# Reordering VectorE and ScalarE in the last two steps of an attention loop: maxima, slab remainders and GELU

## The diff under test

On ScalarE the square of GELU moves from the end of step 5 to step 6, behind the copy of attention's third pair (`take_pair`). GELU's tanh moves behind step 6's call of `exps(7)`, still ahead of `loop_hi(3)`. On VectorE steps 6 and 7 are written out: `loop_lo(1)` comes ahead of `pair_lo(2)`, the maxima of step 7 ahead of `pair_lo(2)`, `loop_lo(2)` and GELU's inner product, and GELU's last product goes from before `normalise(7)` to behind `loop_lo(3)`. The operations and their sizes are the same.

```diff
--- before.py, ScalarE
+++ after.py, ScalarE
                 for n in range(8):
                     if n % 2 == 0 and n:
                         take_pair(n // 2 - 1)
+                    if n == 6:
+                        act.wait_ge(y_rd.s, y_rd(l, 4))
+                        A_(sq[:, 4:8, :], sq[:, 0:4, :], ACT.Square, scale=float(np.sqrt(0.044715))).then_inc(ge_sq.s, 1)
                     act.wait_ge(pt_ps.s, pt_ps(l, n + 1))
...
                     if n == 6:
                         loop_hi(2)
-                        act.wait_ge(ge_in.s, ge_in(l, 1))
-                        A_(sq[:, 4:8, :], sq[:, 4:8, :], ACT.Tanh, scale=float(np.sqrt(2.0 / np.pi)))\
-                            .then_inc(ge_th.s, 1)
...
                     if n + 1 < 8:
                         exps(n + 1)
...
                     if n == 5:
                         loop_hi(1)
-                        act.wait_ge(y_rd.s, y_rd(l, 4))
-                        A_(sq[:, 4:8, :], sq[:, 0:4, :], ACT.Square, scale=float(np.sqrt(0.044715))).then_inc(ge_sq.s, 1)
                     if n == 6:
+                        act.wait_ge(ge_in.s, ge_in(l, 1))
+                        A_(sq[:, 4:8, :], sq[:, 4:8, :], ACT.Tanh, scale=float(np.sqrt(2.0 / np.pi)))\
+                            .then_inc(ge_th.s, 1)
                         loop_hi(3)
```

```diff
--- before.py, VectorE
+++ after.py, VectorE
-                for n in range(8):
+                for n in range(6):
                     h = HALF_IN.get(n)
                     maxima(n)
                     if h:
                         rotate(h)
-                    if n == 7:
-                        dve.wait_ge(ge_th.s, ge_th(l, 1))
-                        stt(y_, g_, 1.0, y_, ALU.add, ALU.mult).then_inc(of_ok.s, 1)
                     normalise(n)
...
-                    if n == 5:
-                        dve.wait_ge(rh_ok.s, rh_ok(l, 1))
-                        tt(r_lo, rr, r_hi, ALU.subtract).then_inc(rl_ok.s, 1)
-                        y_take(dve, l, 3, stt)
-                        loop_lo(0)
-                    if n == 6:
-                        loop_lo(1)
-                        dve.wait_ge(ge_sq.s, ge_sq(l, 1))
-                        stt(g_, g_, 1.0, y_, ALU.add, ALU.mult).then_inc(ge_in.s, 1)
-                        loop_lo(2)
-                    if n == 7:
-                        loop_lo(3)
+                dve.wait_ge(rh_ok.s, rh_ok(l, 1))
+                tt(r_lo, rr, r_hi, ALU.subtract).then_inc(rl_ok.s, 1)
+                y_take(dve, l, 3, stt)
+                loop_lo(0)
+                maxima(6)
+                normalise(6)
+                loop_lo(1)
+                maxima(7)
+                pair_lo(2)
+                loop_lo(2)
+                dve.wait_ge(ge_sq.s, ge_sq(l, 1))
+                stt(g_, g_, 1.0, y_, ALU.add, ALU.mult).then_inc(ge_in.s, 1)
+                normalise(7)
+                loop_lo(3)
+                dve.wait_ge(ge_th.s, ge_th(l, 1))
+                stt(y_, g_, 1.0, y_, ALU.add, ALU.mult).then_inc(of_ok.s, 1)
                 dve.wait_ge(uh_ok.s, uh_ok(l, 1))
                 tt(u_lo[:, :, :], y_, u_hi[:, :, :], ALU.subtract).then_inc(ul_ok.s, 1)
```

## The program it belongs to

```python
for l in range(2):
    h = rms_norm(x, norm1_g[l]);  z = h @ w_in[l]
    ...
    o_a = softmax(q @ k.T * 96 ** -0.5, causal) @ v      # 8 heads, 256 tokens
    o_b = gla_mixer(...)                                 # gated linear attention, 512 wide
    y = gelu(state_space(su));  o_c = y * sigmoid(y @ w_glu + b_glu)
    g = sigmoid(gates + gate_b[l])                       # 3 x 1024
    merged = g[0]*(o_a @ w_br_mla) + g[1]*(o_b @ w_br_gla) + g[2]*(o_c @ w_br_s5)
    x = x + merged @ w_out[l]
    x = x + square(relu(rms_norm(x, norm2_g[l]) @ w_ff1[l])) @ w_ff2[l]
```

## Where the time went without the edit

| | before |
|---|---|
| time, median of 3 | 1516.0 us (1514.16 to 1517.07) |
| profiled execution, its time / its span | 1514.68 us / 1512.9 us |
| granted TensorE clock | 0.997 |
| PE busy | 1473.8 us (97%) |
| VectorE / ScalarE / GpSimd busy | 757.3 (50%) / 700.2 (46%) / 862.9 us (57%) |
| chain that ended last: PE / ACT / issue / POOL / DVE | 84% / 5% / 4% / 3% / 2% |

### One profiled run, no edit

How to read it: one execution, slowest core, us unless ns; L and a number is a source line. 1 busy time by engine, 2 the same in 40 slices (tenths; PEclk the granted TensorE clock), 3 DMA queues, 4 the chain that set the end, 5 groups by cost and what they waited for, 6 DMA issues and landing times.

```text
span 1512.9 us, 24205 instructions
## 1 busy us (share of the span) xinstructions
PE 1473.8 (97%) x9871; PEld 1314.2 (87%) x9871; DVE 757.3 (50%) x1419; ACT 700.2 (46%) x1024; POOL 862.9 (57%) x364
## 2 busy tenths in 40 slices
PE   7999999999999999999999999999999999899998
PEld 7977778988998897777898889889999989799997
DVE  5978877422112697886742221229993454221112
ACT  5644224554444564422555444454445645643444
POOL 5710000878888671000087878868885536688886
PEclk9999999999999999999999999999999999999999
DMA  6633334656666563334455577646664433466654
GB/s 198 173 95 84 98 99 140 194 156 189 187 182 187 157 167 88 90 93 110 138 187 170 183 216 232 189 143 189 183 188 121 131 111 112 140 182 187 188 182 139
DMA packets 321555, 234.48 MB, mean 155 GB/s; under 512 B 9446, under 2 KB 304901, under 8 KB 321444
## 3 DMA queue, kind: packets, MB, share of 16 engines
q1 hardware_dynamic: 321444, 232.93, 52.4%
HBM read 231.82 MB, written 1.09 MB: 154 GB/s over the span
## 4 chain that ended last, share of the span: by engine, by line
PE 84%; ACT 5%; issue 4%; POOL 3%; DVE 2%; DMA 1%; SPq 0%; DVEq 0%; ACTq 0%; POOLq 0%
PE ps L691 20%; PE ps L2007 13%; PE ps L1077 7%; PE ps L1078 7%; PE ps L1079 7%; PE ps L1987 6%; PE ps L1988 6%; PE ps L1989 6%; POOL w_lo L1305 3%; DMA raw<-in_w_in_dram 1%; PE ps L1152 1%; PE ps L1189 1%; PE ps L2127 1%; PE ps L2141 1%; PE ps L2108 1%
## 5 line engine op out<-in xcount | busy, mean ns | idle before, releaser
L1305 POOL TENSOR_TENSOR w_lo<-raw,w_hi 128x1024 fp32r<-128x1024 f32 (+1 forms) x206 | 491.0, 2395 | 495.1 <-ACT w_hi L1339 494.5
L759 POOL TENSOR_TENSOR w_lo<-raw,w_hi 128x1024 fp32r<-128x1024 f32 x154 | 371.6, 2420 | 144.4 <-ACT w_hi L781 142.9
L1339 ACT ACTIVATE w_hi<-raw 128x1024 fp32r<-128x1024 f32 (+1 forms) x206 | 217.3, 1058 | 211.7 <-PE ps L691 94.6
L1077 PE MATMUL ps<-h_hi,w_hi 128*128 128x256 f32 x864 | 246.4, 285 | 1.6 <-DVE h_lo L942 1.2
L1078 PE MATMUL ps<-h_lo,w_hi 128*128 128x256 f32 x864 | 244.3, 283 | 0.0
L1079 PE MATMUL ps<-h_hi,w_lo 128*128 128x256 f32 x864 | 244.2, 283 | 0.0
L1987 PE MATMUL ps<-h_hi,w_hi 128*128 128x256 f32 (+1 forms) x816 | 232.5, 285 | 3.5 <-DVE h_lo L1609 2.0
L1988 PE MATMUL ps<-h_lo,w_hi 128*128 128x256 f32 (+1 forms) x816 | 230.7, 283 | 0.0
L1989 PE MATMUL ps<-h_hi,w_lo 128*128 128x256 f32 (+1 forms) x816 | 230.5, 282 | 0.0
L781 ACT ACTIVATE w_hi<-raw 128x1024 fp32r<-128x1024 f32 x154 | 162.0, 1058 | 141.5 <-PE ps L1079 79.6
L2007 PE MATMUL ps<-hN,raw 128*128 128x256 f32 x768 | 174.9, 383 | 0.0
(11 more groups left out here) (334 smaller groups left out, 2457.9 us busy)
## 6 DMA issues: line engine op xcount, KB each, us to landing
raw<-in_w_in_dram SPq DMA_DIRECT2D x160, 512.0 KB, 3.8
raw<-in_w_ff_dram SPq DMA_DIRECT2D x128, 512.0 KB, 4.0
raw<-in_w_ffn_in_dram SPq DMA_DIRECT2D x44, 512.0 KB, 3.8
raw<-in_w_ffn_out_dram SPq DMA_DIRECT2D x22, 512.0 KB, 3.4
raw<-in_w_out_dram SPq DMA_DIRECT2D x16, 512.0 KB, 3.3
raw<-in_w_br_gla_dram SPq DMA_DIRECT2D x8, 512.0 KB, 3.4
raw<-in_w_br_mla_dram SPq DMA_DIRECT2D x8, 512.0 KB, 4.0
raw<-in_w_br_s_dram SPq DMA_DIRECT2D x8, 512.0 KB, 3.5
```

Of the source, the lines that this page charges most:

```text
L759: nc.gpsimd.tensor_tensor(out=w_lo[(NS * L + i) % RING][:, 0:kt * n], in0=raw[(NS * L + i) % RING][:, 0:kt * n], in1=w_hi[(NS * L + i) % R ...
L1077: MM(out, w[0], x[0], start=first_k, stop=False, skip_group_check=skip)
L1305: nc.gpsimd.tensor_tensor(out=w_lo[(NS * l + i) % RING][:, 0:kt * n], in0=raw[(NS * l + i) % RING][:, 0:kt * n], in1=w_hi[(NS * l + i) % R ...
L1339: A_(w_hi[(NS * l + i) % RING][:, 0:kt * n], raw[(NS * l + i) % RING][:, 0:kt * n], ACT.Copy)\
```

## On the chip

Run time stayed within half a per cent, down by 0.15%.

| | before | after |
|---|---|---|
| time, median of 22 runs each | 1514.36 us (1513.13 to 1517.07) | 1512.72 us (1511.84 to 1514.38) |
| ratio, with its 95% interval | | 0.9985 (0.9979 to 0.9992) |
| profiled execution, its span | 1512.9 us | 1511.3 us |
| granted TensorE clock | 0.997 | 0.997 |
| PE busy | 1473.8 us | 1472.1 us |

The kernel is faster by 1.6 us by the medians; the interval, taken on 1514.36 us, is 1.2 to 3.2 us. The three runs that were known before had a median of 1516.0 us, 1.6 us over the median of all 22 that they are part of: a median of three is uncertain by as much as the change is worth. The runs bound the gain only roughly (the ratio itself stands for 2.3 us), so its parts are sized in the traces.

What follows compares the result with a forecast made beforehand. TensorE was taken to bound the kernel. Of 1.8 us gained per layer, 1.1 us return as a new wait and 0.7 us are kept; 2 x 0.7 = 1.4 us off 1516.0 us gives 1514.6 us, range 1512.4 to 1516.8.

Steps and rivals of the forecast that it cites:

- What bounds the kernel: Steps 6 and 7, both layers: TensorE bounds, losing time only before the second slab (0.67 us) and the third (1.13 us).
- The maxima: Step 7 on VectorE: the last maxima begin near 248.46, not 251.25, and the exponentials are ready near 251.0.
- the first term of the sum: Third gated-linear-attention slab, each layer: TensorE would start it 1.8 us earlier than 253.72.
- the second term: First GLU slab, each layer: GELU's late last product delays the remainders to near 260.9, so 1.1 us return as a wait.
- The sum: Whole kernel: 0.7 us kept per layer, 2 x 0.7 = 1.4 us, and 1516.0 - 1.4 = 1514.6 us.
- Faster or no difference: Whole kernel's time: chance 0.18 for faster by over 0.2%, 0.77 for within 0.2%.
- The feared way to a slower kernel: GELU's last product falls 1.5 us further back, GLU starts 0.8 us later per layer: 1517.6 us; slower by over 0.2%: 0.05.

## Afterwards

### Why the prediction was right in its mechanism and short in its sum

**Main cause.** The kernel became 1.6 us faster because TensorE lost two waits per layer, for a slab remainder and for the last exponentials, which brought the third slab of the gated-linear-attention branch 2.13 us forward; a new wait of 1.28 us before the first GLU slab took more than half of it back. 2.13 - 1.28 = 0.85 us per layer, and 1.70 us in two layers. The new wait comes from program order on VectorE: GELU's last product stood behind the fourth slab's remainder. With that product put ahead of the remainder and nothing else altered, no idle time was left there and the stretch was 2.11 us shorter than before in each layer (1510.71 us, median of 5, against 1515.36 us, median of 21 runs of the kernel before taken beside them).

**What bounds the kernel.** The prediction said that TensorE bounds this stretch and loses time there only at the two waits. The two waits went and TensorE came forward with them, but "only" was not right. A third gap, 0.69 us for ScalarE's copy of transposed probabilities (at 257.94 before), is in every kernel alike and was never touched. And the first GLU matmul of the kernel before was already held by VectorE's chain for up to 0.18 us, which its row doesn't show: it starts 0.30 us behind the matmul ahead of it, against 0.12 us within a slab, and 1.32 us after its slab's remainder begins, as it does after the change, where it plainly waits. In the Trainium skill, "Perfetto Trace Analysis", section "Optimization Strategies", the advice is to speed up the engines that TensorE idles for; here that advice needs a second look, as the same engines then made TensorE idle at the next place.

**The maxima.** They were to start as soon as the last scores are there, with the exponentials ready before the second slab ends. Right: the third slab started with no idle time before it.

**The gain on the way, the first term of the sum.** The prediction took 0.67 + 1.13 = 1.8 us, the idle times beside the two rows. Measured from the start of the last scores to the start of the third slab: 253.72 - 247.43 = 6.29 us before and 252.39 - 248.23 = 4.16 us after, so 2.13 us. This term was mis-sized: the idle time that a row shows is counted from the modelled end of the matmul before it. The four scores matmuls stand with 1.03 us, until 248.46 before, and the next one started at 249.12: 0.67 us of idle. With no wait, after the change, the next one started 0.68 us after the scores' start, 0.35 us before their modelled end. From the scores to the small attention product behind the second slab it took 252.15 - 247.43 = 4.72 us before and 252.02 - 248.23 = 3.79 us after, so the first wait cost 0.93 us and not 0.67. From there to the third slab it took 1.57 us before and 0.37 us after: the second wait cost 1.20 us and not 1.13.

**What is handed back, the second term.** The prediction had the chain of GELU's product, its rounding and the remainders end near 260.9, TensorE done near 259.7 and a wait of 1.1 us, though these two figures give 1.2; measured 1.28 us. The chain ended where it was forecast: counted on the time axis of the kernel before, GLU started at 261.61 - 0.80 = 260.81. The wait is larger as TensorE arrived earlier than forecast, by what the first term lacked.

**The sum.** This is the step that failed, by size: 0.7 us kept per layer and 1.4 us in all were forecast, taken off 1516.0 us; 0.85 and 1.70 us were measured, off 1514.36 us. What is kept hangs only on where GLU starts, and both ends were read roughly: 261.5 for its start before, which was 261.66, and 260.9 for after, which was 260.81. The prediction's two figures give 0.6 us and its sum says 0.7, so 0.15 us of the 0.85 were missed. The larger miss is the starting level, 1.6 us, which came from a median of three runs.

**Faster or no difference.** The prediction put 0.77 on a time within 0.2% and 0.18 on a gain above that. The gain is indeed below 0.2% by the medians (0.11%) and by the ratio (0.15%), but it is a gain: the interval, 0.9979 to 0.9992, leaves no room for no difference. The forecast time doesn't show it, as 1514.6 us is no less than the 1514.36 us that the kernel before takes. It was 1.9 us above the 1512.72 us measured, of which 1.6 us is the level and 0.3 us the gain that was summed too small.

**The feared way to a slower kernel.** It was the same chain, ending 1.5 us later than worked out, for a kernel slower by 0.8 us per layer. It didn't happen: the chain ended within 0.1 us of where it was put. With only the maxima, tanh and GELU's last product moved, and the older order of slab remainder and attention pair kept, the chain ended 0.14 us later than with the whole change, and the kernel was still faster than before (ratio 0.9987, 0.9978 to 0.9996).

### What to carry to other kernels

Before moving work forward for one consumer, follow what it pushes back until its own consumer: here a product left for last cost 1.26 us per layer at a place that showed no wait before, and swapping two instructions gave that back. Size a wait of TensorE from start to start against a case without it, not by the idle time beside the row. Parts of a reordering that share an engine don't add up, so time or trace the parts alone: moving the slab remainder ahead of the attention pair gave 1.11 us per layer, moving the maxima ahead and GELU's product back gave 0.71, and both together 0.85.

### What the runs showed of the hardware

The modelled ends of matmuls hide part of a wait. Four matmuls of 96x256 stand in the timeline with 1.03 us in all, and the next starts 0.68 us after their start when it has nothing to wait for. The Trainium skill says in "Perfetto Trace Analysis", section "Tensor Engine Instruction (MATMUL, LD_WEIGHTS)", that TensorE's end time is a model and not a measurement; this trace agrees, with 0.35 us here. Within a slab a matmul stands with 0.28 us and the next starts 0.12 us after it, so a hold of some 0.16 us shows no idle time at all.

The executions of before and after also differ at two places that the change doesn't touch. The first is the start. ScalarE's rounding of the first weight slab, kernel before:

```profile
8.24 1.06 ACT L1339 ACTIVATE w_hi<-raw 128x1024 fp32r<-128x1024 f32 x1 [1.23 <-DMA raw<-in_w_in_dram]
```

and after the change:

```profile
9.33 1.06 ACT L1339 ACTIVATE w_hi<-raw 128x1024 fp32r<-128x1024 f32 x1 [2.35 <-DMA raw<-in_w_in_dram]
```

ScalarE waited for the first weight slab to land and could round it 1.09 us later in the execution after the change. TensorE's first products started 0.64 us later (16.56 against 15.92), and with a few more of them at a slow pace the delay was 0.80 us by the fifth (17.51 against 16.71). It is the same 0.80 us at the attention loop.

The granted clock can't be read this close to the start. Busy time by stretch (length, then PE, PEld, DVE, ACT and POOL busy, granted clock, DMA share, GB/s), kernel before and then the one in which only the second slab's remainder went ahead of the attention pair:

```profile
17.00:20.00 3.00, 3.00 (x27) 3.00 (x27) 3.00 (x9) 1.74 (x3) 1.83 (x1) 1.00 0.98 315
```

```profile
17.00:20.00 3.00, 3.00 (x20) 3.00 (x20) 3.00 (x9) 1.71 (x3) 1.21 (x1) 1.00 0.98 285
```

The clock stands as 1.00 in both, but the second has 20 matmuls where the first has 27: its products start 0.21 us apart up to 18.82 us and 0.12 us apart behind that. The pace shows what the clock doesn't. The Trainium skill, in "TensorE: Matmul & The Clock Gate", section "What's actually happening", says that the number of slow matmuls at the start varies from run to run of one kernel. These executions agree as far as they differ in just this: the 0.12 us pace is reached with the fourth product before, with the sixth after the change, and with the twelfth in the kernel with only that remainder moved.

The second place is near 1312 us, where TensorE starts 32 small matmuls behind an idle stretch of 4.22 us. Kernel before, then after the change:

```profile
1312.00:1316.00 4.00, 3.68 (x17) 3.69 (x18) 0.00 (x0) 3.15 (x7) 0.62 (x1) 0.50 0.42 120
```

```profile
1312.00:1316.00 4.00, 4.00 (x27) 4.00 (x27) 0.00 (x0) 2.77 (x8) 1.64 (x1) 0.69 0.17 50
```

The granted clock was 0.50 (1.2 GHz) before and 0.69 after, part of that stretch being back at 2.4 GHz, and from the first of these matmuls to the products behind them it took 6.56 us before (1312.32 to 1318.88) and 5.95 us after (1311.30 to 1317.25), 0.6 us less. The two differences, 0.80 and 0.6 us, are nearly as large as the change's gain per layer, and in these two executions they nearly cancel. That they are chance and not an effect of the order was not tested: there is one trace of each kernel.
